# Rows' high parts loaded by converting DMAs, memory loaded last, the opening cut into four pieces

## The chip, the cores and the metric

The kernel runs on the 8 cores of one Trainium2 chip. The cores exchange nothing: each computes one tile of 128 of the 1024 positions, and recomputes what it needs of the tiles before it. The metric is device microseconds of the slowest core. A run's time is a little over the span of its profile, which goes from a core's first instruction to its last.

## The reference

One layer of a streaming encoder on x of 1024 x 1024, f32: a token mixer, cross-attention into 256 memory rows, and a SwiGLU feed-forward, each between two RMS norms. The change lies in the mixer's gated linear attention and in what is loaded beside it:

```python
def gla_mixer(q, k, v, g, a_lr, w_gate_up, b_gate, onorm):
    ...
    loga = jax.nn.log_sigmoid((a_lr @ w_gate_up + b_gate).astype(jnp.float32)) / GATE_TAU
    loga = loga.reshape(B, nc, CHUNK, GLA_HEADS, GLA_DK)
    cum = jnp.cumsum(loga, axis=2)
    cum_end = cum[:, :, -1:]
    k_dec = kc * jnp.exp(cum_end - cum)
    u_c = jnp.einsum('bnchk,bnchv->nbhkv', k_dec, vc)
    a_c = jnp.moveaxis(jnp.exp(cum_end[:, :, 0]), 1, 0)

    def step(state, inp):
        a, u = inp
        state = a[..., None] * state + u
        return state, state
    ...
```

k and a_lr are products of the normed x with slices of w_in. The state that a tile needs is a decayed sum over all tiles before it, so a core goes through up to seven earlier tiles. The other mixer half gates u by a spatial product of the layer-normed sv (gain and bias of 512 each); the attention's keys and values come from RMS-normed memory.

## The kernel before, in words

Every f32 operand is split into a high part in the float32r type and the low remainder, and a product is three TensorE passes (L1181 high x high, L1182, L1183). The high part is ScalarE's copy into a float32r tile (L580 plain, L582 scaled by a column of a norm's gain), the low part VectorE's subtraction (L887, L889). Weights come in slabs of 128 x 2048 (1024 KB): seven raw slots, whose low parts overwrite the raw values, and five slots of high parts. A slab is loaded once the slab seven before it is used up.

The first seven slabs hold no weights but the tiles before the core's own, nearest first, which are called tile 0 to tile 6 here: the first half of such a slab holds the tile turned (its columns, the operand of the keys), the second half the tile as it is (its rows, the operand of the outer products). Slab 7 is the q weights, 8 and 9 v, 10 and 11 the gating sv, 12 and 13 u, and so on to 64 slabs.

The prelude is a pipeline of steps, i = 0 to 10, written out on each engine (loops at L698, L1014, L1360). In step i TensorE multiplies keys i (step 0: the own tile, step i: tile i-1; 24 products of 272 columns in two halves), turns the gate rows (L1222), multiplies gates (L1234) and gate sums (L1257), and from step 4 on adds outer product i-3 (24 products of 256 columns), whose operands are the rows of tile i-4 and the decayed keys kd. Step 8 has the q product in place of keys, steps 9 and 10 v's. ScalarE squares a tile's rows for its norm (L564), makes rstd by Ln and Exp, takes the exponentials and logarithms of the gates, splits high parts, and reads keys from PSUM (L619, L621). In before, the high part of the rows of tile 0 is made in step 3 and those of tiles 1 to 6 in steps 4 to 9 (L719, L728, L743), each a pass of 128 x 1024. VectorE does the low parts, the gates and kd, in an order of its own. GpSimd makes constants, then the short sums of the total gates (L511, L518).

What sets the order: each engine runs its list in order and waits on semaphores, so an instruction that waits holds up all behind it. SyncE issues every load, in the order of L408 to L446: own tile turned, columns and key weights in two halves, tile 0's columns (L416), x_own, tile 1's columns, gate weights, tile 0's rows, then columns and rows in turn, memory after tile 4's columns (L425), turned memory after tile 5's (L427), the spatial weights, then the slabs as slots come free. The two vectors of the layer norm are broadcast by two loads after slab u 0 (L436, L437), behind a wait for memory's squares (L748, steps 4 and 5).

Of the kernel before, what the change touches and what calls it, by code (L numbers as in the profile page):

```python
# [19 lines left out]
F32 = mybir.dt.float32  # L20
# [5 lines left out]
P = 128  # L26
# [19 lines left out]

ORDER = [("x", 7), ("q", 1), ("v", 2), ("sv", 2), ("u", 2), ("g", 2), ("K0", 2), ("wo", 4), ("K1", 2),
# [35 lines left out]
def build(nc, x_tiles, x_own, x_own_t, mem, mem_t, w_ka, columns, weights, w_ffn_c, w_gate, sg_ln_g, sg_ln_b,  # L83
# [12 lines left out]
    MEM_NORM, MEM_TURN = range(4, 4 + MT), range(6, 6 + KT // 2)  # L96
# [5 lines left out]
    with ctx:  # L102
# [26 lines left out]
        early = region(KT * KA * 4 * 2 + 2 * KT * KW * 4)  # L129
        wka_raw = place("wka_raw", [P, KT, KA], F32, early)  # L130
        wka_lo = place("wka_lo", [P, KT, KA], F32R, early)
        wka_hi = place("wka_hi", [P, KT, KA], F32R, early + KT * KA * 4)
        kxT_hi = place("kxT_hi", [P, KT, KW], F32R, early + KT * KA * 8)
        kxT_lo = place("kxT_lo", [P, KT, KW], F32R, early + KT * KA * 8 + KT * KW * 4)
# [10 lines left out]
        actT_at = region(4 * K)  # L145
        actT_raw = place("actT_raw", [P, KT, P], F32, actT_at)
        actT_lo = place("actT_lo", [P, KT, P], F32R, actT_at)
# [53 lines left out]
        ln_rows = place("ln_rows", [P, 2, VW], F32, late)  # L201
# [13 lines left out]
        VECTORS = [("mem", KT), ("mix", KT), ("x", KT), ("ffn", KT), ("onorm", HEADS), ("bsp", HEADS)]  # L215
        cols = sbuf("cols", [P, sum(w for _, w in VECTORS)])
# [47 lines left out]
        def sem(name):  # L264
# [4 lines left out]
        xT_hi_ready, xT_lo_ready, x_hi_ready, x_lo_ready = (sem("xT_hi_ready"), sem("xT_lo_ready"),  # L269
                                                             sem("x_hi_ready"), sem("x_lo_ready"))  # L270
        hi_ready, lo_ready, slab_used = sem("hi_ready"), sem("lo_ready"), sem("slab_used")
        cols_landed, own_landed = sem("cols_landed"), sem("own_landed")
        ownT_landed = [sem(f"ownT_landed{h}") for h in range(2)]
        wka_landed = [sem(f"wka_landed{h}") for h in range(2)]
        rows_landed = [sem(f"rows_landed{s}") for s in range(NPRE)]
        mem_landed, memT_landed, gate_landed, ws_landed = sem("mem_landed"), sem("memT_landed"), sem("gate_landed"), sem("ws_landed")
# [36 lines left out]


# [67 lines left out]
        def _(sp):  # L382
# [73 lines left out]
        def _(pool):  # L456
# [63 lines left out]

            for i in range(1, TILES):
                total(i)
                if i == 4:
                    pool.wait_ge(mem_squared, MT)
                    rsqrt(rstd_mem[:, :], ss_mem[:, :]).then_inc(mem_rstd, 1)
# [18 lines left out]
        def _(act):  # L544
# [8 lines left out]
            def square_tile(i):  # L553
# [8 lines left out]
                if i - 1 in MEM_NORM and i < TILES - 1:  # L562
                    act.wait_ge(mem_squared, i - MEM_NORM[0])
# [111 lines left out]
            for h in range(2):  # L675
                ks = slice(h * KT // 2, (h + 1) * KT // 2)
                act.wait_ge(ownT_landed[h], 16)
                nc.scalar.activation(actT_hi[:, ks, :], actT_raw[:, ks, :], ACT.Copy).then_inc(own_hi_ready, 1)
                if h == 0:
                    act.wait_ge(cols_landed, 16)  # L680
                act.wait_ge(wka_landed[h], 16)
                for k in range(h * KT // 2, (h + 1) * KT // 2):
                    nc.scalar.activation(wka_hi[:, k, :], wka_raw[:, k, :], ACT.Copy,
                                         scale=col["mix"][:, k:k + 1]).then_inc(wka_hi_ready, 1)

            split_to(0)
            square_tile(0)
            rstd_log(0)
            rstd_exp(0)
# [901 lines left out]
```

## Time and profile before

| | |
|---|---|
| median of 3 runs | 298.01 us (297.75 to 298.64) |
| the profiled execution | 298.08 us |
| its span, slowest core | 296.3 us |
| spans of the 8 cores | 295.0 to 296.3 us |
| busy, of the span | TensorE 94%, VectorE 81%, ScalarE 76%, GpSimd 8% |
| HBM read | 79.12 MB, 269 GB/s over the span |

All rows are of core 0, the slowest. PE is TensorE, DVE VectorE, ACT ScalarE, POOL GpSimd, SP SyncE; a q behind an engine's name marks its queue or its issues. Times in the rows are us from the span's start. Ends of matmuls are modelled, so the spacing of their starts tells more than their length.

### The profile page before, as it was taken

To read this page: it belongs to the slowest core of one execution; us is meant where nothing else is said; L and a number is where in the kernel's file an instruction comes from. 1 tells how busy PE (TensorE), PEld (TensorE's weight loads), DVE (VectorE), ACT (ScalarE), POOL (GpSimd) and SP (SyncE) were. 2 spreads that over 40 slices of the span, in tenths; PEclk is the share of its full clock that TensorE was granted. 3 is DMA by queue.
4 is the path that set the end of the run, shared out by engine and by line. 5 is a ranking of instruction groups with operands and counts; after the bars stand their busy time and mean duration, and the time that the engine had idled before them with its cause. 6 is when DMAs were issued, how large, how long until landed. Compare 5 with 4: busy or idle time off the path is not lost.

```text
span 296.3 us, 4368 instructions; the slowest of 8 cores (295.0 to 296.3 us)
## 1 busy us (share of the span) xinstructions
PE 279.8 (94%) x1630; PEld 244.5 (83%) x1630; DVE 239.0 (81%) x323; ACT 225.9 (76%) x361; POOL 22.9 (8%) x50
## 2 busy tenths in 40 slices
PE   4788999999999999999999999999999999999991
PEld 4677899888897799899888789868888888888880
DVE  0647887899978988978987875859999979997923
ACT  2789999988969987759856655669999678886700
POOL 3000215231001200010000000020000000000001
PEclk9999999999999999999999999999999999999997
DMA  6999995445899999998999798999999999999302
GB/s 124 317 321 342 328 322 171 145 142 173 203 294 282 288 310 334 338 336 293 273 245 345 228 282 270 283 332 321 343 332 248 324 346 332 336 338 343 134 0 71
DMA packets 13974, 79.94 MB, mean 270 GB/s; under 512 B 1664, under 2 KB 2048, under 8 KB 6656
## 3 DMA queue, kind: packets, MB, share of 16 engines
q1 hardware_dynamic: 13952, 79.65, 85.8%
q8 instruction: 13, 0.21, 0.3%
q14 instruction: 9, 0.07, 0.1%
HBM read 79.12 MB, written 0.52 MB: 269 GB/s over the span
## 4 chain that ended last, share of the span: by engine, by line
PE 61%; DVE 10%; ACT 4%; DMA 4%; issue 2%; POOL 0%; POOLq 0%; DVEq 0%; ACTq 0%
PE ps L1181 20%; PE ps L1183 19%; PE ps L1182 19%; DMA raw<-in_weights 4%; DVE low L889 4%; PE ps L1344 2%; DVE low L887 1%; ACT high L582 1%; DVE memT_lo L962 1%; DVE res L984 1%; DVE top L1130 0%; ACT junk L660 0%; DVE val_lo L1102 0%; ACT L776 0%; DVE probs L1128 0%
## 5 line engine op out<-in xcount | busy, mean ns | idle before, releaser
L889 DVE SCALAR_TENSOR_TENSOR low<-raw,cols,high 128x512 fp32r<-128x512 f32 (+3 forms) x80 | 71.8, 959 | 7.4 <-ACT high L582 7.4
L887 DVE TENSOR_TENSOR low<-raw,high 128x1024 fp32r<-128x1024 f32 x56 | 66.6, 1227 | 8.4 <-ACT high L580 8.1
L1181 PE MATMUL ps<-high,actT_hi 128*128 128x512 f32 (+1 forms) x184 | 70.1, 381 | 0.2 <-DVE low L889 0.2
L1182 PE MATMUL ps<-high,actT_lo 128*128 128x512 f32 (+1 forms) x184 | 69.2, 376 | 0.0
L582 ACT ACTIVATE high<-raw,cols 128x512 fp32r<-128x512 f32 (+3 forms) x80 | 64.9, 884 | 5.5 <-PE ps L1183 2.9
L580 ACT ACTIVATE high<-raw 128x1024 fp32r<-128x1024 f32 x56 | 56.2, 1052 | 13.8 <-DMA raw<-in_weights 13.6
L1183 PE MATMUL ps<-low,actT_hi 128*128 128x512 f32 (+1 forms) x144 | 54.4, 378 | 0.0
L1181 PEld LDWEIGHTS ps<-high,actT_hi 128*128 128x128 f32 x184 | 34.6, 188 | 7.1 <-issue 0.6
L1182 PEld LDWEIGHTS ps<-high,actT_lo 128*128 128x128 f32 x184 | 34.6, 188 | 5.9
L1183 PEld LDWEIGHTS ps<-low,actT_hi 128*128 128x128 f32 x144 | 27.0, 188 | 5.2
L889 DVE SCALAR_TENSOR_TENSOR low_extra<-raw_extra,cols,high 128x1024 fp32r<-128x1024 f32 (+1 forms) x20 | 22.3, 1173 | 0.3 <-ACT high L582 0.3
L582 ACT ACTIVATE high<-raw_extra,cols 128x1024 fp32r<-128x1024 f32 (+1 forms) x20 | 20.1, 1058 | 1.4 <-PE ps L1183 1.2
L1181 PE MATMUL ps<-wka_hi,high 128*128 128x272 f32 x56 | 17.0, 304 | 1.8 <-DVE low L887 1.8
L1181 PE MATMUL ps<-memT_hi,high 128*128 128x256 f32 x64 | 18.4, 287 | 0.2 <-DVE low L887 0.2
L1183 PE MATMUL ps<-memT_lo,high 128*128 128x256 f32 x64 | 18.1, 283 | 0.0
L1182 PE MATMUL ps<-memT_hi,low 128*128 128x256 f32 x64 | 18.1, 283 | 0.0
L1181 PE MATMUL ps<-kd_hi,high 128*128 128x256 f32 x56 | 17.4, 311 | 0.6 <-DVE kd_lo L969 0.5
L1181 PE MATMUL ps<-high,hT_hi 128*128 128x512 f32 x44 | 17.2, 391 | 0.0
L1182 PE MATMUL ps<-high,hT_lo 128*128 128x512 f32 x44 | 17.1, 389 | 0.0
L1183 PE MATMUL ps<-wka_lo,high 128*128 128x272 f32 x56 | 16.2, 289 | 0.0
L1182 PE MATMUL ps<-wka_hi,low 128*128 128x272 f32 x56 | 16.1, 288 | 0.0
L1183 PE MATMUL ps<-kd_lo,high 128*128 128x256 f32 x56 | 15.8, 282 | 0.0
(209 smaller groups left out, 565.6 us busy)
## 6 DMA issues: line engine op xcount, KB each, us to landing
raw<-in_weights SPq DMA_DIRECT2D x46, 1024.0 KB, 11.4
raw_extra<-in_weights SPq DMA_DIRECT2D x10, 1024.0 KB, 10.8
raw<-in_x_tiles SPq DMA_DIRECT2D x14, 512.0 KB, 16.7
raw_extra<-in_w_ffn_c SPq DMA_DIRECT2D x4, 768.0 KB, 11.8
raw<-in_w_ffn_c SPq DMA_DIRECT2D x4, 768.0 KB, 13.3
wka_raw<-in_w_ka SPq DMA_DIRECT2D x2, 544.0 KB, 7.7
mem_raw<-in_mem SPq DMA_DIRECT2D x1, 1024.0 KB, 20.3
memT_raw<-in_mem_t SPq DMA_DIRECT2D x1, 1024.0 KB, 21.0
```

The source lines that it names most:

```text
L580: ins = nc.scalar.activation(hi_of(s)[:, cs], raw_of(s)[:, cs], ACT.Copy)
L582: ins = nc.scalar.activation(hi_of(s)[:, cs], raw_of(s)[:, cs], ACT.Copy, scale=g)
L887: ins = nc.vector.tensor_tensor(lo_of(s)[:, cs], raw_of(s)[:, cs], hi, ALU.subtract)
L889: ins = nc.vector.scalar_tensor_tensor(out=lo_of(s)[:, cs], in0=raw_of(s)[:, cs], scalar=g, in1=hi, op0=ALU.mult, op1=ALU.subtract)
L962: nc.vector.scalar_tensor_tensor(out=memT_lo[:, k, :], in0=memT_raw[:, k, :], scalar=col["mem"][:, k:k + 1], in1=memT_hi[:, k, :].bitcast( ...
L984: nc.vector.scalar_tensor_tensor(out=res[:, qs], in0=ybuf[:, qs], scalar=rstd_y[:, n:n + 1], in1=res[:, qs], op0=ALU.mult, op1=ALU.add).th ...
L1181: nc.tensor.matmul(dst, fh, mh, start=first, stop=False, skip_group_check=True)
L1182: nc.tensor.matmul(dst, fl, mh, start=False, stop=False, skip_group_check=True)
L1183: return nc.tensor.matmul(dst, fh, ml, start=False, stop=last, skip_group_check=True)
L1344: ins = nc.tensor.transpose(ps[:, TBANK[name][part], k * P:(k + 1) * P], src[:, (first + k) * P:(first + k + 1) * P], ident[:, :])
```

## The change

Four things change, and two follow from them.

1. The high part of the rows of tiles 0 to 6 is no longer made by ScalarE. GpSimd issues a DMA of the same 512 KB from HBM into the float32r tile, which converts on the way, once the raw rows have landed and the slot of the high part is free. The raw rows are still loaded, for the squares and the low parts. These seven issues stand in GpSimd's list between the gate sums.
2. Memory and turned memory are loaded behind all x tiles; memory's squares go from steps 4 and 5 to steps 7 and 8, and its rsqrt on GpSimd behind all gate sums.
3. The opening (columns of the norms, the own tile turned, the key weights) becomes one host-made array in four pieces, each with two key blocks of both operands, the first also with the norms' columns; tile 0's columns come in two halves, each split and waited for by itself. ScalarE reads keys 0 before it splits tile 1's columns. Ten warm-up products become six.
4. The layer norm's two vectors are repeated to 128 rows by the host and come in one load, issued after slab sv 0 in place of u 0.

The diff's core:

```diff
-            for h in range(2):
-                ks = slice(h * KT // 2, (h + 1) * KT // 2)
-                sp.dma_start(actT_raw[:, ks, :], x_own_t[h].rearrange("p (k n) -> p k n", n=P)).then_inc(
-                    ownT_landed[h], 16)
-                if h == 0:
-                    sp.dma_start(cols[:, :], columns).then_inc(cols_landed, 16)
-                sp.dma_start(wka_raw[:, ks, :], w_ka[h].rearrange("p (k n) -> p k n", n=KA)).then_inc(
-                    wka_landed[h], 16)
-            slab(0)
+            first = NCOLS + PIECE
+            sp.dma_start(open_raw[:, 0:first], opening[0:P * first].rearrange("(p n) -> p n", n=first)).then_inc(
+                open_landed[0], 16)
+            for n in range(1, PIECES):
...
+            sp.dma_start(raw_of(0)[:, 0:D // 2], x_tiles[0, 0, :, 0:D // 2]).then_inc(first_landed, 16)
+            sp.dma_start(raw_of(0)[:, D // 2:D], x_tiles[0, 0, :, D // 2:D]).then_inc(slab_landed[0], 16)
             sp.dma_start(res[:, :], x_own).then_inc(own_landed, 16)
...
             for s in range(2, NPRE):
                 slab(s)
                 rows(s - 1)
-                if s == 4:
-                    sp.dma_start(mem_raw[:, :, :], mem.rearrange("(t p) d -> p t d", p=P)).then_inc(mem_landed, 16)
-                elif s == 5:
-                    sp.dma_start(memT_raw[:, :, :], mem_t.rearrange("p (k n) -> p k n", k=KT)).then_inc(memT_landed, 16)
             rows(NPRE - 1)
+            sp.dma_start(memT_raw[:, :, :], mem_t.rearrange("p (k n) -> p k n", k=KT)).then_inc(memT_landed, 16)
+            sp.dma_start(mem_raw[:, :, :], mem.rearrange("(t p) d -> p t d", p=P)).then_inc(mem_landed, 16)
             sp.dma_start(wsT[:, :, :], w_spatial).then_inc(ws_landed, 16)
...
-                if SLABS[s] == ("u", 0):
+                if SLABS[s] == ("sv", 0):
                     sp.wait_ge(mem_squared, MT)
-                    sp.dma_start(ln_rows[:, 0, :], sg_ln_g.broadcast_to([P, VW])).then_inc(ln_landed, 16)
-                    sp.dma_start(ln_rows[:, 1, :], sg_ln_b.broadcast_to([P, VW])).then_inc(ln_landed, 16)
+                    sp.dma_start(ln_rows[:, :, :], ln_vectors.rearrange("p (k n) -> p k n", n=VW)).then_inc(
+                        ln_landed, 16)
...
+            def rounded_rows(s):
+                pool.wait_ge(rows_landed[s], 16)
+                if s >= NH:
+                    pool.wait_ge(slab_used, s - NH + 1)
+                pool.dma_start(hi_of(s)[:, D:2 * D], x_tiles[s, 1]).then_inc(rounded_landed[s], 16)
+
+            rounded_rows(0)
+            rounded_rows(1)
             for i in range(1, TILES):
+                if i + 1 < NPRE:
+                    rounded_rows(i + 1)
                 total(i)
...
-            split_to(0)
+            act.wait_ge(first_landed, 16)
+            nc.scalar.activation(hi_of(0)[:, 0:D // 2], raw_of(0)[:, 0:D // 2], ACT.Copy).then_inc(first_hi, 1)
+            act.wait_ge(slab_landed[0], 16)
+            nc.scalar.activation(hi_of(0)[:, D // 2:D], raw_of(0)[:, D // 2:D], ACT.Copy).then_inc(xT_hi_ready, 1)
+            next_slab[0] = 1
             square_tile(0)
             rstd_log(0)
             rstd_exp(0)
+            read_ka(0)
             split_to(1)
-            read_ka(0)
...
-                if i == OUTER - 1:
-                    split_half(0, 1, x_hi_ready)
...
-                if OUTER <= i < NPRE:
-                    split_half(i - 3, 1, x_hi_ready)
...
-                    if i - 3 < NPRE:
-                        split_half(i - 3, 1, x_hi_ready)
...
             def rows_lo(s):
-                split_half(s, 1, x_hi_ready, s + 1, x_lo_ready)
+                dve.wait_ge(rows_landed[s], 16)
+                split_half(s, 1, rounded_landed[s], 16, x_lo_ready)
...
-            for _ in range(10):
+            for _ in range(6):
```

## Rows read from the trace of the kernel before

**Rows 1.** The page: busy us, share and instructions per engine; GB/s in 40 slices.

```profile
PE 279.8 (94%) x1630; PEld 244.5 (83%) x1630; DVE 239.0 (81%) x323; ACT 225.9 (76%) x361; POOL 22.9 (8%) x50
...
GB/s 124 317 321 342 328 322 171 145 142 173 203 294 282 288 310 334 338 336 293 273 245 345 228 282 270 283 332 321 343 332 248 324 346 332 336 338 343 134 0 71
```

**Rows 2.** Stretches: length, PE, PEld, DVE, ACT, POOL busy, PEclk, DMA share, GB/s.

```profile
10.00:15.00 5.00, 4.34 (x24) 4.08 (x23) 3.96 (x8) 3.92 (x8) 0.00 (x0) 1.00 1.00 315
15.00:20.00 5.00, 3.84 (x28) 3.60 (x29) 2.29 (x5) 4.62 (x11) 0.00 (x0) 1.00 1.01 337
20.00:25.00 5.00, 4.47 (x36) 4.26 (x35) 2.82 (x7) 4.27 (x12) 0.00 (x0) 1.00 1.02 328
...
30.00:35.00 5.00, 4.38 (x32) 3.83 (x30) 4.71 (x11) 4.64 (x12) 1.65 (x3) 1.00 1.01 337
...
40.00:45.00 5.00, 5.00 (x41) 4.95 (x41) 4.29 (x8) 4.87 (x14) 0.73 (x1) 1.00 0.95 308
...
55.00:60.00 5.00, 4.76 (x36) 4.29 (x35) 5.00 (x14) 5.00 (x14) 0.27 (x1) 1.00 0.34 80
```

**Rows 3.** The chain of waits, in order of time: start us, us, what.

```profile
55.87 0.22 DVE a_rows L915
...
67.74 0.42 DVE kd_lo L969
...
68.21 0.39 PE ps L1181
```

**Rows 4.** Loads of tile 0's columns and of the q slab: issue, and landing.

```profile
L396 SPq DMA_DIRECT2D raw<-in_x_tiles x1: 431/431/431, 3.1 to 3.1; - x1
...
DMA to landing us min/median/max: 10.0/10.0/10.0
...
L402 SPq DMA_DIRECT2D raw<-in_weights x1: 327/327/327, 37.4 to 37.4; - x1
...
DMA to landing us min/median/max: 9.1/9.1/9.1
```

**Rows 5.** Timeline of PE, 9 to 34 us: start us, us, what, idle before.

```profile
9.69 0.57 PE L1181 MATMUL ps<-wka_hi,actT_hi 128*128 128x272 f32 x1 [1.27 <-DVE wka_lo L995]
...
15.53 0.39 PE L1181 MATMUL ps<-wka_hi,high 128*128 128x272 f32 x1 [1.19 <-DVE low L887]
...
19.55 0.39 PE L1181 MATMUL ps<-wka_hi,high 128*128 128x272 f32 x1 [0.62 <-DVE low L887]
...
33.55 0.39 PE L1181 MATMUL ps<-kd_hi,high 128*128 128x256 f32 x1 [0.24 <-DVE kd_lo L969]
```

**Rows 6.** Timeline of ACT, 14 to 31 us.

```profile
14.66 1.06 ACT L564 ACTIVATE sq_junk<-res 128x1024 f32<-128x1024 f32 x1 [0.44 <-DMA res<-in_x_own]
...
22.36 1.06 ACT L564 ACTIVATE sq_junk<-raw 128x1024 f32<-128x1024 f32 x1 [0.60 <-DMA raw<-in_x_tiles]
...
26.21 1.06 ACT L564 ACTIVATE sq_junk<-raw 128x1024 f32<-128x1024 f32 x1
...
28.92 1.99 ACT L580 ACTIVATE high<-raw 128x1024 fp32r<-128x1024 f32 x2
```

**Rows 7.** Timeline of DVE, 30 to 60 us.

```profile
30.00 1.23 DVE L887 TENSOR_TENSOR low<-raw,high 128x1024 fp32r<-128x1024 f32 x1 [0.53 <-ACT high L580]
...
59.18 0.47 DVE L954 SCALAR_TENSOR_TENSOR kd<-k_sb,rstd,e_sb 128x256 f32<-128x256 f32 x1
```

**Rows 8.** Timeline of ACT, 53 to 59 us, steps 7 and 8.

```profile
53.39 1.69 ACT L582 ACTIVATE high<-raw,cols 128x256 fp32r<-128x256 f32 x4
...
55.16 0.45 ACT L621 ACTIVATE k_sb<-ps,rstd 128x256 f32<-128x256 f32 x1
...
58.07 0.36 ACT L637 ACTIVATE e_sb<-ps 128x256 f32<-128x256 f32 x1
```

**Rows 9.** Stretches of one microsecond in the opening, columns as in rows 2.

```profile
3.00:4.00 1.00, 0.22 (x1) 0.22 (x2) 0.00 (x0) 0.42 (x1) 0.55 (x6) 1.00 0.93 93
...
8.00:9.00 1.00, 0.42 (x2) 0.12 (x1) 0.00 (x0) 0.52 (x2) 0.00 (x0) 1.00 1.24 382
```

More of the change, by code:

```diff
@@ L44 @@
 EXTRA = 4
+VECTORS = [("mem", 8), ("mix", 8), ("x", 8), ("ffn", 8), ("onorm", HEADS), ("bsp", HEADS)]
+NCOLS = sum(w for _, w in VECTORS)
+PIECES = 4
+PIECE = 2 * (P + KA)
 ORDER = [("x", 7), ("q", 1), ("v", 2), ("sv", 2), ("u", 2), ("g", 2), ("K0", 2), ("wo", 4), ("K1", 2),
@@ L80, in width, with build @@
     return 2 * HC if SLABS[s][0] == "C" else SW
-def build(nc, x_tiles, x_own, x_own_t, mem, mem_t, w_ka, columns, weights, w_ffn_c, w_gate, sg_ln_g, sg_ln_b,
+def build(nc, x_tiles, x_own, opening, mem, mem_t, weights, w_ffn_c, w_gate, ln_vectors,
           w_spatial, norm_mix_post, norm_x_post, norm_ffn_post, out):
@@ L94, in build @@
     QUARTERS = 4
-    MEM_NORM, MEM_TURN = range(4, 4 + MT), range(6, 6 + KT // 2)
+    MEM_NORM, MEM_TURN = range(7, 7 + MT), range(6, 6 + KT // 2)
     SQUARED_AHEAD = (1, 2, 3, TILES - 1)
@@ L200, in build @@
         oqT = sbuf("oqT", [P, 2, P])
-        ln_rows = place("ln_rows", [P, 2, VW], F32, late)
+        ln_rows = place("ln_rows", [P, 2, VW], F32, late + 4 * K)
         ident = sbuf("ident", [P, P])
@@ L673, in _ @@
                                                                act_func_set_id=EXP_LN_TABLES))
[L675 to L683, printed above, removed]
-                                         scale=col["mix"][:, k:k + 1]).then_inc(wka_hi_ready, 1)
-            split_to(0)
+            for n in range(PIECES):
+                act.wait_ge(open_landed[n], 16)
+                nc.scalar.activation(actT_hi[:, 2 * n:2 * n + 2, :], open_x(n), ACT.Copy).then_inc(own_hi_ready, 1)
+                for k in range(2 * n, 2 * n + 2):
+                    nc.scalar.activation(wka_hi[:, k, :], open_wka(k), ACT.Copy,
+                                         scale=col["mix"][:, k:k + 1]).then_inc(wka_hi_ready, 1)
+            act.wait_ge(first_landed, 16)
[3 more added lines that the diff above has]
+            next_slab[0] = 1
             square_tile(0)
@@ L985, in post_norm @@
                                                    in1=res[:, qs], op0=ALU.mult, op1=ALU.add).then_inc(x_ready, 1)
-            for h in range(2):
-                ks = slice(h * KT // 2, (h + 1) * KT // 2)
-                dve.wait_ge(own_hi_ready, h + 1)
-                nc.vector.tensor_tensor(actT_lo[:, ks, :], actT_raw[:, ks, :], actT_hi[:, ks, :].bitcast(F32),
+            for n in range(PIECES):
+                ks = slice(2 * n, 2 * n + 2)
+                dve.wait_ge(own_hi_ready, n + 1)
+                nc.vector.tensor_tensor(actT_lo[:, ks, :], open_x(n), actT_hi[:, ks, :].bitcast(F32),
                                         ALU.subtract).then_inc(own_lo_ready, 1)
-                for k in range(h * KT // 2, (h + 1) * KT // 2):
+                for k in range(2 * n, 2 * n + 2):
                     dve.wait_ge(wka_hi_ready, k + 1)
-                    nc.vector.scalar_tensor_tensor(out=wka_lo[:, k, :], in0=wka_raw[:, k, :],
+                    nc.vector.scalar_tensor_tensor(out=wka_lo[:, k, :], in0=open_wka(k),
                                                    scalar=col["mix"][:, k:k + 1], in1=wka_hi[:, k, :].bitcast(F32),
@@ L1558 @@
     shared = {
-        "mem": inputs["mem"][0], "mem_t": slabs(inputs["mem"][0].T, KT)[0], "w_ka": slabs(np.concatenate([k, a], axis=1), KT // 2), "columns": columns,
+        "mem": inputs["mem"][0], "mem_t": slabs(inputs["mem"][0].T, KT)[0],
         "weights": weights, "w_ffn_c": slabs(gate_up(2 * D, 2 * D + HC), 1), "w_gate": w_gate,
-        "sg_ln_g": inputs["sg_ln_g"], "sg_ln_b": inputs["sg_ln_b"],
+        "ln_vectors": np.tile(np.concatenate([inputs["sg_ln_g"].reshape(-1), inputs["sg_ln_b"].reshape(-1)]), (P, 1)),
         "w_spatial": inputs["w_spatial"][0].transpose(2, 0, 1), "norm_mix_post": inputs["norm_mix_post"],
@@ L1568, in turned, with opening @@
         return tile.reshape(P, KT, P).transpose(2, 1, 0).reshape(P, D)
+    w_ka = np.concatenate([k, a], axis=1).reshape(KT, P, KA)
+    def opening(tile):
+        own = tile.reshape(P, KT, P).transpose(1, 2, 0)
+        pieces = [np.concatenate([own[2 * n], own[2 * n + 1], w_ka[2 * n], w_ka[2 * n + 1]], axis=1)
+                  for n in range(PIECES)]
+        pieces[0] = np.concatenate([columns, pieces[0]], axis=1)
+        return np.concatenate([piece.reshape(-1) for piece in pieces])
     tiles = x.reshape(CORES, P, D)
@@ L1578 @@
         maps.append(dict(shared, x_tiles=before, x_own=np.ascontiguousarray(tiles[c]),
-                         x_own_t=np.ascontiguousarray(
-                             turned(tiles[c]).reshape(P, 2, D // 2).transpose(1, 0, 2))))
+                         opening=opening(tiles[c])))
     nc = bacc.Bacc("TRN2", target_bir_lowering=False, num_devices=CORES)
-    names = ["x_tiles", "x_own", "x_own_t", "mem", "mem_t", "w_ka", "columns", "weights", "w_ffn_c", "w_gate",
-             "sg_ln_g", "sg_ln_b", "w_spatial", "norm_mix_post", "norm_x_post", "norm_ffn_post"]
+    names = ["x_tiles", "x_own", "opening", "mem", "mem_t", "weights", "w_ffn_c", "w_gate",
+             "ln_vectors", "w_spatial", "norm_mix_post", "norm_x_post", "norm_ffn_post"]
     args = [nc.dram_tensor("in_" + name, maps[0][name].shape, mybir.dt.from_np(maps[0][name].dtype),
```

67 lines of the change are left out of this document (40 added, 27 removed).

## The prediction

> **What bounds the kernel now.** I read the page first, then the stretches, the chain of waits, and the timelines of the first 60 us. TensorE is busy 279.8 of 296.3 us [rows 1]: a gain has to come out of its few idle pieces, and a wait that opens a hole before them is paid in full. The part that the change touches is the prelude, some 0 to 86 us, in which the tiles of x pass through keys, gates and outer products. In it three resources are short in turn. Up to 45 us it is the DMA queue: its 16 engines are busy 0.95 to 1.02 of the time and move 308 to 337 GB/s [rows 2], and in the whole run no slice of the page does better than 346 [rows 1]. ScalarE joins in, busy 4.87 of 5 us at 40 and all 5 at 55, where VectorE is full too [rows 2]. The chain of waits says the same for the end of the prelude: it runs through VectorE, from the gate rows at 55.87 over the split of the q slab to the low part of the decayed keys at 67.74, which lets TensorE start the sixth outer product at 68.21 [rows 3]. From there TensorE is packed to 86 us, and the rest is the same slab pipeline as ever. So whatever the change does to the time at which VectorE gets to 55.87 is what the kernel's end moves by, unless the change alters what follows; it does not.
>
> **The change part by part.**
>
> *The opening.* The same bytes come in another cut. In front of x tile 0's columns lay 1620 KB (256 + 20 + 544 + 256 + 544); now 420 + 3 x 400, again 1620. Half a slab of columns more makes 2132 KB, with x_own 2644, with tile 1's columns 3156, as before. Since the queue is the limit, each of these lands when it did: tile 0 at 3.1 + 10.0 = 13.1 us [rows 4]. TensorE gains at first. It waited 1.27 us for its first product at 9.69 and 1.19 us for tile 0's low part at 15.53 [rows 5]; with operands in four pieces and tile 0 in halves, keys of tile 0 can start at about 13.9 (its halves land near 12.2 and 13.1; each takes half a ScalarE pass and half a VectorE pass, 0.5 and 0.6 us). But ScalarE then waits for the same landings: x_own at 14.66, tile 1's rows at 22.36, idle before each [rows 6]. The gate norm of step 0 still begins at 14.66, and reading keys 0 now comes ahead of tile 1's split, so that split ends at about 18.0, not 17.4. VectorE had begun tile 1's low part only at 18.3, so keys of tile 1 start 0.2 us earlier than 19.55 [rows 5] and the rest of the lead is lost. I take 0. Four warm-up products less lie in front of a wait that remains; 0. Should TensorE's first products run slower for it, that falls before waits of 1.19 and 0.62 us [rows 5], which absorb most of it; 0 to 0.5.
>
> *Rows' high parts.* Seven ScalarE passes of 1.04 us go: one in step 3 (the second of the pair at 28.92 [rows 6]), one each in steps 4 to 9. In steps 4 to 6 TensorE has no hole left, so they hide there. In step 3 it counts: VectorE was idle 0.53 us for it at 30.00 [rows 7], and TensorE 0.24 us ahead of the first outer product at 33.55 [rows 5], with smaller pieces between; the pass is worth at most its 0.95 us (1.99 for the pair, less 1.04). After 55 us VectorE is the limit and its work stays, so ScalarE's relief gives nothing.
>
> *What comes in their place.* Seven transfers of 512 KB issued by GpSimd, 3584 KB in all. The trace has no transfer of that kind and no second data queue. Issuing costs GpSimd time that it has: it is busy 22.9 us of the whole run [rows 1]. Its sums now stand behind the waits for rows; with 2 MB of memory gone from ahead of them, the rows of tiles 3 to 6 land, by the count below, at about 33, 37, 41 and 44 us, near or ahead of the sums behind them; 0 to 0.5.
>
> *The queue.* All seven are issued before the q slab has landed: the last waits for the second outer product and the fourth gate total, about 48 us. The q slab lies last in SyncE's queue, behind memory and spatial weights, whose place ahead of it does not change. It landed at 37.4 + 9.1 = 46.5, and ScalarE came to it at 53.39 [rows 4, 8]: 6.9 us of slack. From tile 0 to q, 10624 KB took 33.4 us, 326 GB/s (KB of 1024 bytes); the four stretches with the engines' share at 1.00 or more moved 315 to 337, mean 329 [rows 2]. Now 14208 KB lie between. At 330 GB/s that is 44.1 us, so q lands at 57.2. The bounds: at 346, the best slice, 55.1; at 315, the slowest full stretch, 59.3. I take 330 since it is the full rate of this very stretch.
>
> *In the Trainium skill, the page DMA: Bandwidth & Descriptors (section "Issuing engines are not separate DMA queues") says that transfers started by sync, scalar or gpsimd end on the same 16 engines and interleave. By that rule the 3584 KB come wholly on top, as in the sum; were it not so, the sum would be the first rival's. No run here shows it.*
>
> *What hangs on q.* ScalarE stands at q's first half (1.69 us), and queued behind it are the reading of keys 7, q's second half and step 8's decays. Keys 7 were read by 55.61, 2.22 us after 53.39 [rows 8]; now at 57.2 + 2.22 = 59.4. VectorE takes the gate rows from them; it came there at 55.87, 0.26 us after they were ready [rows 3, 8], so it now comes 3.8 - 0.26 = 3.5 us late, TensorE's turn of the gate rows and the q product stand behind it, and from then on VectorE's row is as full as before.
>
> *Memory.* Its two squares (1.06 + 0.2 us) leave steps 5 and 6, where TensorE is packed, for steps 7 and 8, where a rows pass of 1.04 went: 0.2 us more in each, under VectorE's cover (the decays of step 8 were ready at 58.43 and taken at 59.18 [rows 7, 8]); without that cover 0.4. Transposed memory, 11392 KB after tile 0 with six rounded loads among them, lands at 48.5 us, and ScalarE wants it three instructions before 53.39; 0. SyncE now waits for these squares ahead of the second gating slab, which itself waits for the fifth outer product; 0 to 0.5.
>
> *The norm rows.* One load of 512 KB in place of two of 256 KB, earlier by two slabs and with the same bytes, wanted long after; 0.
>
> The sum: +3.5 us, against the profiled execution's own 298.08 us (span 296.3 and 1.8 around it), which stands 0.07 over the median of 298.01. Forecast 301.6 us. A difference under 0.3%, 0.9 us, can't be told from none here.
>
> **Rivals.**
>
> 1. *The queue keeps up, and the kernel is faster.* It decides at 14208 KB in 53.39 - 13.1 = 40.3 us, 361 GB/s. For it: one microsecond, 8 to 9, shows 382 GB/s [rows 9], and a second queue may fill what one leaves. Against it: no slice passes 346. Then the 0.95 us of step 3 is what remains: 297.1 us. The Trainium skill, DMA: Bandwidth & Descriptors (section "Specifications"), puts the limit of HBM at about 358 GB/s for a core; by that, an estimate, q would be 0.4 us late and the time about 298.2.
>
> 2. *The opening's slow stretch goes.* From 3 to 4 us only 93 GB/s arrive at a share of 0.93 [rows 9], and the two microseconds behind it look alike. If the new cut avoids this (three microseconds at 315 in place of 110 GB/s, 615 KB, worth 1.95 us), every landing moves up, q to 55.3: late by 1.9, less 0.26: 299.7 us. For it: the slow packets are those of the keys' weights, which are cut anew. Against it: the same bytes at the same moment.
>
> 3. *Only the first steps suffer.* A rounded load is 1.6 us of the queue, and two lie ahead of tile 2's rows, which by the count above then land at 27.8. ScalarE squared them at 26.21 [rows 6], so it is 1.6 us late; less the 0.95 of step 3, plus 0.35 for tile 0's low rows, which now stand ahead of a gate that is wanted, the first outer product (33.55) starts 1.0 us late. If q is in time all the same, that is the whole: 299.1 us.
>
> 4. *A converting transfer costs twice a plain one, or is served last.* Then 3584 KB more in the queue's time, 11.1 us: 312.7 us. Served last, tile 0's high rows would come near 46 us where VectorE wants them at 30.00: worse still. Nothing in the trace speaks for it, nothing excludes it.
>
> 5. *The change doesn't take the work off ScalarE.* It can't be: the passes are gone from its list.
>
> **How the numbers follow.** The forecast's case, q late by 2 to 6 us, gets 0.50; its bounds are 299.6 (346 GB/s) and 303.7 (315). Rival 1 gets 0.24, rival 2 0.10, rival 3 0.08, rival 4 0.08. The range leaves out rival 4 and the outermost of rival 1 and of the first case, under 0.2 in all: 297.0 to 303.7. Slower by over 0.9 us: the first case, 0.07 of rival 2, 0.05 of rival 3 and rival 4, 0.70. Faster: two thirds of rival 1, whose 297.1 lies at the edge, 0.16. The same: what is left, 0.14. The first case holds half of all, and its own range is 299.6 to 303.7.
>
> **What would show it.** In the changed profile: DMA share at 1.0 past 45 us, to about 57; the q slab landing between 55 and 59, 18 to 20 us after its issue near 38; ScalarE idle 2 to 6 us in front of its first q pass, put down to that transfer; VectorE's gate rows of step 7 near 59.4; TensorE idle 2 to 3 us between the fourth outer product and q; all later rows the same at that distance. The opening right: keys 1 start before 14.5 and keys 2 near 19.4. It is wrong if ScalarE reaches q and finds it landed, if the rounded loads take far from 1.6 us of the engines' time each, or if the hole is made up before 86 us, which would mean that VectorE's row was not the limit.

## The result and the profile after

The changed kernel takes 308.57 us in the median of 9 runs, the kernel before beside it 298.03 (10 runs): a ratio of 1.0354, with a 95% interval of 1.0339 to 1.0368, so 10.5 us slower. The prediction was slower by 3.6. (Executions in which the cores of a die ran at a lower granted clock, one in each of the two medians, are left out of this ratio and of every one below.) The profiled execution spans 306.5 us on its slowest core, core 1; the other cores lie at 305.7 to 306.4.

The page of the changed kernel, with its slices and its DMA queues, answers to [rows 1]:

```profile
PE 283.8 (93%) x1622; PEld 245.3 (80%) x1622; DVE 238.6 (78%) x326; ACT 221.5 (72%) x357; POOL 25.7 (8%) x57
...
PEclk9979999959999999999999999999999999999997
...
GB/s 181 297 325 316 334 324 333 312 182 165 181 220 252 280 329 339 329 341 304 221 307 346 134 271 321 290 323 330 331 329 362 326 312 334 329 347 284 2 0 68
...
q0 software_dynamic: 1008, 3.67, 3.6%
```

The converting loads have a queue of their own, q0, with 3.67 MB; their packets took 3.6% of the 16 engines' span, 1.6 us for each of the seven, as the prediction had it. TensorE is busy 4.0 us longer although it does no more products, and its granted clock falls to a half in one slice, from 61 to 69 us. Stretches of it, columns as in [rows 2]:

```profile
20.00:25.00 5.00, 5.00 (x31) 5.00 (x30) 2.75 (x6) 4.66 (x12) 0.55 (x1) 0.68 1.02 318
...
50.00:55.00 5.00, 5.00 (x41) 4.95 (x41) 3.25 (x8) 1.38 (x4) 1.46 (x2) 1.00 1.05 326
55.00:60.00 5.00, 1.24 (x11) 1.03 (x9) 0.00 (x0) 0.60 (x2) 0.00 (x0) 1.00 0.98 306
60.00:65.00 5.00, 1.78 (x7) 1.52 (x8) 3.26 (x9) 5.00 (x15) 0.00 (x0) 0.58 0.95 320
65.00:70.00 5.00, 5.00 (x34) 5.00 (x34) 3.83 (x10) 5.00 (x12) 2.24 (x2) 0.74 0.12 49
```

From 55 to 60 us VectorE does nothing at all, ScalarE 0.60 us of work, TensorE 1.24, and the DMA engines are full: all three wait for a transfer. Before, VectorE was busy 5.00 of these 5 us [rows 2]. The clock is also low from 20 to 25 us: 0.50 from 20 to 23, after an idle 1.53 us of TensorE ahead of 18.60. The prediction allowed 0 to 0.5 us for slower products in the opening; the first outer product comes earlier all the same, as shown below.

The transfer that all wait for at 55 us is the q slab. Its load, and who waited for it, answer to [rows 4]:

```profile
L415 SPq DMA_DIRECT2D raw<-in_weights x1: 327/327/327, 36.7 to 36.7; - x1
...
  ACT high L603: 8.0, 1
...
DMA to landing us min/median/max: 22.7/22.7/22.7
```

It lands at 59.4, against 46.5 before. What the core moved from the landing of tile 0's second half to there:

```profile
12.70:59.40 46.70, 41.14 (x299) 39.08 (x297) 30.20 (x58) 32.44 (x83) 11.15 (x16) 0.96 1.02 323
```

ScalarE's timeline at that place answers to [rows 8]:

```profile
50.98 0.40 ACT L652 ACTIVATE za<-za 128x256 f32<-128x256 f32 x1
59.40 1.70 ACT L603 ACTIVATE high<-raw,open_raw 128x256 fp32r<-128x256 f32 x4 [8.02 <-DMA raw<-in_weights]
...
61.18 0.46 ACT L642 ACTIVATE k_sb<-ps,rstd 128x256 f32<-128x256 f32 x1
```

ScalarE is done with all else at 51.4, 2.0 us ahead of the kernel before, and only waits the longer for it. VectorE's gate rows follow from the reading of the keys:

```profile
61.74 0.23 DVE L929 SCALAR_TENSOR_TENSOR a_rows<-ps,rstd,a_rows 128x16 fp32r<-128x16 f32 x1 [7.07 <-ACT k_sb L642]
```

They stood at 55.87 [rows 3]: 5.9 us later. TensorE's timeline, in the same form as [rows 5], shows the opening, the hole, and what comes behind it:

```profile
13.44 0.39 PE L1201 MATMUL ps<-wka_hi,high 128*128 128x272 f32 x1 [0.16 <-DVE low L1022]
...
18.60 0.39 PE L1201 MATMUL ps<-wka_hi,high 128*128 128x272 f32 x1 [1.53 <-DVE low L901]
...
32.86 0.39 PE L1201 MATMUL ps<-kd_hi,high 128*128 128x256 f32 x1 [0.27 <-DVE kd_lo L983]
...
62.02 0.48 PE L1245 MATMUL ps<-ident,a_rows 128*128 128x128 f32 x1 [5.78 <-DVE a_rows L929]
63.70 0.55 PE L1201 MATMUL ps<-high,actT_hi 128*128 128x256 f32 x1 [1.19 <-DVE low L903]
64.05 0.41 PE L1202 MATMUL ps<-high,actT_lo 128*128 128x256 f32 x1
64.26 0.41 PE L1203 MATMUL ps<-low,actT_hi 128*128 128x256 f32 x1
...
67.64 0.28 PE L1201 MATMUL ps<-high,actT_hi 128*128 128x256 f32 x1
67.76 0.28 PE L1202 MATMUL ps<-high,actT_lo 128*128 128x256 f32 x1
...
74.92 0.39 PE L1201 MATMUL ps<-kd_hi,high 128*128 128x256 f32 x1
```

The first outer product starts at 32.86, 0.7 us earlier than before; the q product's first pass at 63.70. Its products then start 0.21 us apart until 67.6, where the clock is back, and 0.12 apart from there. The sixth outer product stands at 74.92, against 68.21 [rows 3]: 6.7 us late. The span is 10.2 us longer. So 3.5 us are lost between 75 us and the end, where TensorE has almost no idle time in either kernel. They show only in the spacing of the products. Eleven starts in a row in a packed stretch of 512-column products, first the kernel before, then the changed one (first and last of the eleven):

```profile
212.68 0.39 PE L1183 MATMUL ps<-low_extra,actT_hi 128*128 128x512 f32 x1
...
214.95 0.39 PE L1181 MATMUL ps<-high,actT_hi 128*128 128x512 f32 x1
```

```profile
212.79 0.39 PE L1203 MATMUL ps<-low,actT_hi 128*128 128x512 f32 x1
...
215.12 0.39 PE L1201 MATMUL ps<-high,actT_hi 128*128 128x512 f32 x1
```

Ten steps take 2.27 us before and 2.33 after: 227 and 233 ns each, at a granted clock of 1.00 in both. Some 700 such products lie behind 75 us in the trace (156 + 156 + 124 + 32 with actT, the rest with turned memory and hT); 5 to 6 ns each are 3.5 to 4.2 us. The modelled lengths, 0.39 us, tell nothing of it.

### The profile page after: what moved, and what is told of

It is laid out like the page before. It is cut to its first block, busy times and chain, and to the rows that moved or that the text cites. A ratio compares the mean times of both kernels' runs of the same rounds, so it can differ in the third digit from the quotient of the medians.

```text
span 306.5 us, 4366 instructions; the slowest of 8 cores (305.7 to 306.5 us)
## 1 busy us (share of the span) xinstructions
PE 283.8 (93%) x1622; PEld 245.3 (80%) x1622; DVE 238.6 (78%) x326; ACT 221.5 (72%) x357; POOL 25.7 (8%) x57
## 3 DMA queue, kind: packets, MB, share of 16 engines
q0 software_dynamic: 1008, 3.67, 3.6%
## 4 chain that ended last, share of the span: by engine, by line
PE 70%; DMA 14%; DVE 6%; ACT 4%; SPq 3%; issue 2%; POOL 0%; POOLq 0%; DVEq 0%; ACTq 0%
PE ps L1201 23%; PE ps L1202 22%; PE ps L1203 22%; DMA raw<-in_weights 7%; DMA raw<-in_x_tiles 6%; DVE low L903 3%; PE ps L1367 2%; ACT high L603 2%; SPq L419 1%; SPq L409 1%; DVE res L998 1%; DVE low L901 1%; ACT junk L681 0%; ACT L790 0%; SPq L427 0%
## 5 line engine op out<-in xcount | busy, mean ns | idle before, releaser
L903 DVE SCALAR_TENSOR_TENSOR low<-raw,open_raw,high 128x512 fp32r<-128x512 f32 (+3 forms) x80 | 71.8, 959 | 8.3 <-ACT high L603 8.2
L603 ACT ACTIVATE high<-raw,open_raw 128x512 fp32r<-128x512 f32 (+3 forms) x80 | 65.2, 884 | 14.4 <-DMA raw<-in_weights 10.7
L1201 PE MATMUL ps<-high,actT_hi 128*128 128x512 f32 (+1 forms) x184 | 71.7, 389 | 1.2 <-DVE low L903 1.2
L1202 PE MATMUL ps<-high,actT_lo 128*128 128x512 f32 (+1 forms) x184 | 70.8, 385 | 0.0
L901 DVE TENSOR_TENSOR low<-raw,high 128x1024 fp32r<-128x1024 f32 x55 | 65.6, 1236 | 4.6 <-ACT high L601 4.5
L1203 PE MATMUL ps<-low,actT_hi 128*128 128x512 f32 (+1 forms) x144 | 55.7, 387 | 0.0
L601 ACT ACTIVATE high<-raw 128x1024 fp32r<-128x1024 f32 x48 | 48.0, 1054 | 8.9 <-DMA raw<-in_weights 6.1
L903 DVE SCALAR_TENSOR_TENSOR low_extra<-raw_extra,open_raw,high 128x1024 fp32r<-128x1024 f32 (+1 forms) x20 | 22.4, 1174 | 0.5 <-ACT high L603 0.3
L603 ACT ACTIVATE high<-raw_extra,open_raw 128x1024 fp32r<-128x1024 f32 (+1 forms) x20 | 20.1, 1058 | 1.5 <-PE ps L1203 1.5
L515 POOL TENSOR_SCALAR var<-ss_y 128x1 f32<-128x1 f32 x3 | 0.9, 301 | 181.2 <-ACT junk L681 181.2
```

The lines of the kernel that those rows point to most:

```text
L515: link(pool.tensor_scalar(v, src, other, EPS, ALU.add, ALU.add))
L601: ins = nc.scalar.activation(hi_of(s)[:, cs], raw_of(s)[:, cs], ACT.Copy)
L603: ins = nc.scalar.activation(hi_of(s)[:, cs], raw_of(s)[:, cs], ACT.Copy, scale=g)
L901: ins = nc.vector.tensor_tensor(lo_of(s)[:, cs], raw_of(s)[:, cs], hi, ALU.subtract)
L903: ins = nc.vector.scalar_tensor_tensor(out=lo_of(s)[:, cs], in0=raw_of(s)[:, cs], scalar=g, in1=hi, op0=ALU.mult, op1=ALU.subtract)
L1201: nc.tensor.matmul(dst, fh, mh, start=first, stop=False, skip_group_check=True)
```

## The experiments

Three losses were thus to be told apart: the wait for q, the clock behind it, and the slower products. What differs for the last in the program is only where the tiles lie. The opening's array holds the norms' columns, 160 bytes of each partition, ahead of the key weights, and the region of the key weights has 32 KB where it had 33. So actT (the turned activations, the stationary operand of most later products) and all tiles allocated behind it lie 864 bytes nearer to the front than before, which is 160 less 1024.

**The place of the tiles, in the changed kernel.**

```diff
+        region(K - NCOLS * 4)
         cols_at = region(NCOLS * 4)
```

> The changed kernel with 864 unused bytes ahead of the norms' columns, so that the key weights, actT and all behind them lie at the offsets of the kernel before, and not 160 bytes further. Theory (place): the products of 512 columns, which start 232 to 237 ns apart in the changed kernel and 227 in the one before, come at 227 again; some 580 of them gain 5 to 7 ns, 3.0 to 4.0 us: about 305.2 us against 308.6. The q slab still lands near 59.4 and ScalarE still waits 8 us for it. Rival (the spacing comes from something else, the traffic or the program): 308.6, spacing 232 to 237 as it was.

With the 864 bytes actT and all behind it lie exactly where the kernel before has them; the key weights lie 1024 bytes further.

Measured: 306.9 us, ratio 1.0272 (1.0237 to 1.0306), against 1.0354 without the bytes. The median core of a die comes down from 306.1 and 306.2 us to 302.4 and 302.9. Eleven starts:

```profile
212.76 0.39 PE L1203 MATMUL ps<-high,actT_lo 128*128 128x512 f32 x1
...
215.03 0.39 PE L1204 MATMUL ps<-low,actT_hi 128*128 128x512 f32 x1
```

2.27 us again, and ScalarE still waits 7.4 us for q. The place of the tiles was a cause. The time gained 2.4 us by the ratios, less than the 3.4 expected, while the die medians gained 3.2 to 3.7: the cores lie further apart in this run (301.4 to 304.1), and the time is that of the slowest.

**The place, in the kernel before.**

```diff
+        region(160)
         early = region(KT * KA * 4 * 2 + 2 * KT * KW * 4)
```

> The kernel before with 160 unused bytes behind the high slots, so that the key weights, actT and all behind them lie where the changed kernel has them; nothing else is changed. Theory (place): products of 512 columns 232 to 237 ns apart, 301.0 to 301.8 us. Rival (place does nothing): 298.0 us, 227 ns.

Here actT and all behind it lie 160 bytes further than before, 1024 bytes from where the changed kernel has them.

Measured: 303.0 and 303.4 us, ratio 1.0159 (1.0125 to 1.0193); the die medians rise from 295.6 and 295.3 to 299.0 and 298.4.

```profile
212.66 0.39 PE L1183 MATMUL ps<-high,actT_lo 128*128 128x512 f32 x1
...
214.99 0.39 PE L1184 MATMUL ps<-low_extra,actT_hi 128*128 128x512 f32 x1
```

2.33 us: unused bytes alone make the products slow. The 3.1 to 3.4 us of the medians fit the theory; the slowest core stands 2.5 us above the next one, and why that one does is not shown.

**Which places, and whose.** Two more runs of the kernel before with 64 and with 256 unused bytes, and one (of the kernel without converting loads and with its tiles in place, further below) with 160 bytes behind actT, so that actT stays and memory and hT move.

> The kernel before with 64 unused bytes behind the high slots in place of 160. If only offsets that are no multiple of 64 bytes are slow (160 is 2.5 times 64): products of 512 columns 227 ns apart, 298.0. If every shift from a multiple of 1024 is slow: 232 to 237 ns, 301 to 303.

> The kernel before with 256 unused bytes behind the high slots. If the places must be multiples of 128 or 256 bytes: 227 ns and 298.0. If a larger step is asked (512 or 1024): 231 to 237 ns, 301 to 302.

> The aligned run with ScalarE's rows with 160 unused bytes behind actT, so that actT, the key weights and the extra slabs stay, and x_own, memory and all behind them move by 160 bytes. If a product is slow by the place of its own stationary tile: those with actT stay at 227 ns, those with turned memory and hT as the stationary tile go to 231 to 237 ns, some 120 products, about 0.7 us. If any shifted tile slows every product: all at 232 or more, 301.

Eleven starts each with 64 bytes, with 256 bytes, and, in the third kernel, with turned memory and with actT as the stationary tile:

```profile
212.79 0.39 PE L1182 MATMUL ps<-high,actT_hi 128*128 128x512 f32 x1
...
215.12 0.40 PE L1183 MATMUL ps<-high,actT_lo 128*128 128x512 f32 x1
```

```profile
212.62 0.39 PE L1183 MATMUL ps<-high,actT_lo 128*128 128x512 f32 x1
...
214.88 0.39 PE L1184 MATMUL ps<-low_extra,actT_hi 128*128 128x512 f32 x1
```

```profile
156.15 0.40 PE L1207 MATMUL ps<-high,memT_lo 128*128 128x512 f32 x1
...
158.49 0.39 PE L1208 MATMUL ps<-low,memT_hi 128*128 128x512 f32 x1
...
212.75 0.39 PE L1206 MATMUL ps<-high,actT_hi 128*128 128x512 f32 x1
...
215.01 0.39 PE L1207 MATMUL ps<-high,actT_lo 128*128 128x512 f32 x1
```

64 bytes are as bad as 160 (2.33 us; 301.7 us in one run), 256 cost nothing (2.26 us; 298.2). The third kernel took 298.8 us in one run. In it ten steps with the shifted stationary tile take 2.34 us, with the unshifted one 2.26, in one and the same run; the moving tiles, high and low, had not moved in either. So it is the stationary tile's own place that sets the spacing. 128 bytes were not tried.

**No converting loads.** ScalarE makes the rows' high parts again, all else of the change stays, the shifted places too.

```diff
-            rounded_rows(0)
-            rounded_rows(1)
...
+                if i == OUTER - 1:
+                    split_half(0, 1, x_hi_ready)
...
+                if OUTER <= i < NPRE:
+                    split_half(i - 3, 1, x_hi_ready)
...
-                dve.wait_ge(rows_landed[s], 16)
-                split_half(s, 1, rounded_landed[s], 16, x_lo_ready)
+                split_half(s, 1, x_hi_ready, s + 1, x_lo_ready)
```

> The changed kernel without the seven converting loads: ScalarE makes the high parts of the rows again, at the places of the kernel before; opening, memory's place and norm rows stay as changed. Theory (the bytes in front of q): q lands near 48 (59.4 less 3584 KB at 315 to 330 GB/s), ScalarE finds it landed, TensorE has no hole of 6 us at 56 and its clock stays up in 60 to 68; the spacing of 227 to 234 ns stays worse: 298.0, less some 1 us of the new opening, plus 3.3 for the place: 299.5 to 301. Rival (memory behind all tiles or the new opening costs by itself): 302 or more, with a wait near 50 us on memory or on tile columns.

Measured: 301.2 and 301.4 us against 298.1 to 299.0 beside it. The load of q:

```profile
L416 SPq DMA_DIRECT2D raw<-in_weights x1: 327/327/327, 36.8 to 36.8; - x1
...
DMA to landing us min/median/max: 9.6/9.6/9.6
```

It lands at 46.4 and nobody waits for it; the products are still 232 ns apart. With the 864 bytes added:

> The run with ScalarE's rows (memory late, new opening, norm rows as changed) with the 864 unused bytes of the aligned run: everything of the change but the converting loads and the shifted places. Theory: products of 512 columns at 227 ns; the 3.2 to 3.5 us of the place go from 301.3, so 297.4 to 298.1, within 0.3% of the kernel before. Rival (the new opening is worth what its first keys gain, 1 us or more): 297.0 or less. Rival (memory behind all tiles costs): 299 or more.

Ratio 1.0005 (0.9990 to 1.0019): the same as before. Memory behind all tiles, the new opening and the host's norm rows together cost nothing and bring nothing that this interval, 0.6 us to either side, could show.

**Plain loads in place of converting ones.** The kernel without converting loads, and GpSimd loads the same rows once more, without conversion, into a spare place at the same points of its list (a load that nothing reads). They are issued within 1.1 us of the converting ones.

```diff
+        spare = place("spare", [P, 3, D], F32, early)
...
-                pool.dma_start(hi_of(s)[:, D:2 * D], x_tiles[s, 1]).then_inc(rounded_landed[s], 16)
+                if s >= 3:
+                    pool.wait_ge(rounded_landed[s - 3], 16)
+                pool.dma_start(spare[:, s % 3, :], x_tiles[s, 1]).then_inc(rounded_landed[s], 16)
```

> As the run with ScalarE's rows, and GpSimd also loads the rows a second time into a spare place, with plain f32 loads of the same 512 KB at the same points of its list; nothing reads them. Theory (the bytes in front of q): q lands at 59 to 60 as with converting loads and the time is within 1 us of the changed kernel, 308 to 309.5. Rival (converting makes a transfer dearer): q lands by 56 and the time is 302 to 305.

Measured: 308.9 us twice, ratio 1.0350 (1.0318 to 1.0382), as the changed kernel's 1.0354. The load of q:

```profile
L417 SPq DMA_DIRECT2D raw<-in_weights x1: 328/328/328, 36.4 to 36.4; - x1
...
  ACT high L610: 6.8, 1
...
DMA to landing us min/median/max: 22.9/22.9/22.9
```

59.3, as with conversion: it is the extra bytes, and converting them delays q no further. (The packets of the second queue took 3.2% of the 16 engines' span here, 3.6% with conversion.) ScalarE, which does the seven passes here, waits 1.2 us less for it, and the time is the same: what the change took off ScalarE it gave to this wait.

**The clock.** The aligned kernel with 26 products whose results nobody uses, on TensorE while it waits for q.

```diff
+                if i == TILES:
+                    for _ in range(26):
+                        nc.tensor.matmul(ps[:, 7, KW:KW + P], later[:, :], ident[:, :], start=True, stop=True)
```

> The aligned run with 26 products of 128 columns (0.21 us each, results unused) on TensorE while it waits for q. Theory (part of the loss is the clock): the granted clock stays at 1.0 in 58 to 70, the 24 products of q start 0.12 apart and not 0.21, and 1.2 to 1.9 us come back: 304.3 to 305.4 against 306 to 306.9 of the aligned run. Rival (VectorE sets the pace behind q, the slow products are hidden): no change, 306.

Measured: 304.1 us, ratio 1.0204 (1.0189 to 1.0219), against 1.0272 without them: 2.0 us back. The stretches:

```profile
60.00:65.00 5.00, 3.66 (x31) 3.46 (x31) 3.73 (x11) 5.00 (x15) 0.00 (x0) 1.00 0.96 311
65.00:70.00 5.00, 4.70 (x36) 4.27 (x36) 4.97 (x11) 5.00 (x12) 2.24 (x2) 1.00 0.21 88
```

The granted clock stays at 1.00, and q's products start 0.12 us apart. So the clock was part of the loss.

**Memory behind q.** Can what is left of the gain be kept? The aligned kernel with converting loads, and turned memory, memory and spatial weights loaded behind the first sv slab; their splits and squares were put behind the keys' turned products.

> The aligned run with its seven converting loads kept, and turned memory, memory and spatial weights (2304 KB) loaded behind q, v and the first sv slab; their splits and squares move behind the keys' turned products, the norm rows behind u 1. Theory (bytes in front of q): 11904 KB lie between tile 0 and q, at 310 to 330 GB/s q lands at 49.6 to 52.1; ScalarE, ready at 51.4, waits under 1 us, TensorE has no hole at 56 and keeps its clock; what taking the passes off ScalarE and the new opening give, 0.9 to 1.2 us at 55, is then kept: 296.6 to 297.3. Rival (converting loads cost more than the bytes in front of q): 299 or more. Rival (the moved memory work delays the key slabs at 103): 298 to 300, with a wait of TensorE there.

Ratio 1.0146 (1.0124 to 1.0167): the wait for q is gone (it lands at 47.4) and the time is not what was expected. On core 0 TensorE starts the sixth outer product at 65.65, 2.6 us ahead of [rows 3]; then two new waits, both shown on the profiled core 5:

```profile
35.79 0.67 PE L1281 MATMUL ps<-loga,later_and_total 128*128 128x256 f32 x2 [1.91 <-POOL loga L531]
...
89.13 1.13 PE L1438 MATMUL ps<-v_sb,kdec_own 64*64 64x128 f32 x16 [3.08 <-ACT v_sb L776]
```

The second is on all eight cores: ScalarE's copy of v stood behind the moved splits of memory, which was my misplacement. The first is on this core alone, and shows the danger in GpSimd's list:

```profile
32.71 0.58 POOL L539 DMA_DIRECT2D high<-in_x_tiles  x1 [3.94 <-DMA raw<-in_x_tiles]
...
34.93 0.71 POOL L531 TENSOR_TENSOR loga<-row_sums,row_gates 1x256 f32<-1x256 f32 x1
```

GpSimd stood 3.94 us at the issue of tile 3's converting load, since that tile's rows came late on this core, and the gate sum that TensorE needs stood behind it. The time lies in the range of the first rival, 299 or more, but by these waits: the mean of the cores is 3.1 us above the kernel before, and the last run below, with the same converting loads, takes as long as the kernel before.

**Reordered.** Turned memory right behind q, memory and spatial weights behind v 1, the gate sums ahead of the converting loads of tiles 3 to 6.

```diff
+                if SLABS[s] == ("q", 0):
+                    sp.dma_start(memT_raw[:, :, :], mem_t.rearrange("p (k n) -> p k n", k=KT)).then_inc(memT_landed, 16)
+                elif SLABS[s] == ("v", 1):
...
-                if i + 1 < NPRE:
-                    rounded_rows(i + 1)
+                if i == 1:
+                    rounded_rows(2)
                 total(i)
+                if 1 < i < NPRE - 1:
+                    rounded_rows(i + 1)
```

> The aligned run, converting loads kept, with turned memory loaded right behind q, memory and spatial weights behind v 1, memory's squares in steps 9 and 10, the norm rows behind u 0 as before the change, and GpSimd's gate sums ahead of the converting loads of tiles 3 to 6. Theory: q lands at 47 to 51 and nobody waits for it; the 2.5 us by which the run with memory behind q led the kernel before at 68 us are kept, since nothing is moved behind the keys' turned products any more: 295.3 to 296.5, faster than both kernels. Rival (sv 0 or v, now behind memory, come late, or VectorE's memory work takes the lead back): 297.5 to 299, with TensorE waiting between 60 and 90 us.

Ratio 1.0075 (1.0050 to 1.0101); the cores lie 294.5 to 298.2 apart. Now turned memory came too late: it landed at 52.2 on core 1, ScalarE stood at it with q already there, and TensorE waited 1.6 and 1.5 us ahead of 53.9 on cores 0 and 1, and not at all on core 2, where it landed 2 us earlier. In the last run its splits stand at the end of the steps:

> The reordered run, in which turned memory landed at 52.2 and was wanted 2 us earlier; here its splits stand at the end of steps 7 to 10 on ScalarE and on VectorE, behind the reading of the keys and the split of the step's slab. Theory: q lands at 48 to 49, turned memory at 52 and is wanted at 55 or later; TensorE has no hole at 52 and carries its lead of 1.1 us at 55 through the rest, as VectorE is full from there on: 296.5 to 297.3, under the kernel before by more than 0.3%. Rival (VectorE's row, full from 55 to 80, or a late sv slab takes the lead back): 297.7 to 298.4, the same as before. Rival (GpSimd's waits in front of the gate sums on single cores): above 298.4 with cores 1 us apart.

Ratio 0.9997 (0.9984 to 1.0011). Nobody waits for q or for turned memory any more, and q's product starts 1.2 to 2.0 us ahead of the kernel before, core by core in the two profiles. VectorE takes 0.7 us of this back on every core before the keys' turned products at 79 us; 0.5 to 1.3 us are left there, and still at 102 us. The rest goes far behind the prelude. On the slowest core, core 6:

```profile
59.15 0.39 PE L1205 MATMUL ps<-kd_hi,high 128*128 128x256 f32 x1 [0.76 <-DVE kd_lo L987]
...
159.52 2.01 ACT L605 ACTIVATE high<-raw 128x1024 fp32r<-128x1024 f32 x2 [4.01 <-DMA raw<-in_weights]
...
169.91 1.09 PE L1371 MATMUL ps<-ident,probs 128*128 128x128 f32 x8 [1.29 <-DVE probs L1160]
```

The first wait is for VectorE. The last is too, but VectorE's rows there begin behind ScalarE's split of a weight slab, which waited 4.01 us for its load. The chain that ended last runs through this load, in the kernel before (first, on its core 0) as in this one:

```profile
147.17 12.62 DMA raw<-in_weights
```

```profile
145.82 13.68 DMA raw<-in_weights
```

On cores 1 and 6, the two that end last, the lead turns into 0.3 and 0.8 us of lag at that place; on cores 0 and 4 it lasts to the end, 1.6 us. The time is that of the slowest core. Each profile is one execution, and no run moved this load.

None of the twelve kernels beats the kernel before.

## Why the prediction was wrong, point by point

In ratios to the kernel before, each times 298.0 us: the changed kernel +10.5; with its tiles in place +8.1; with the clock kept as well +6.1; without the converting loads, tiles in place, +0.1. So the place of the tiles cost 2.4 us (3.2 to 3.7 by the die medians), the clock 2.0, and the converting loads, through the late q slab, 6.0. By the mean of all cores in place of the slowest the three are 2.9, 1.6 and 5.5: each share is known to about half a microsecond.

*The queue and what hangs on q* (predicted 57.2, 3.8 us late, 3.5 at the end): the mechanism was right, with the DMA engines full past 55 and ScalarE idle in front of q's first pass; its sizes were not. q landed 22.7 us after its issue, not 18 to 20, and ScalarE stood idle 8.0 us, not 2 to 6. The rate was nearly right: from the landing of tile 0's second half, 3.1 + 9.6 = 12.7, to 59.4 the core moved 323 GB/s, not 330, which is 0.9 us. The count failed: 323 GB/s over 46.7 us are some 14730 KB, and the prediction counted 14208. The other 520 KB, 1.7 us, must be for the most part of the slabs behind q, the next of which was issued at 43.2 us: the queue began on them before q was whole. In the kernel before, 324 GB/s over its 33.4 us gave the count within 1%. With tile 0 there 0.4 us sooner q was 2.2 us later than forecast. Put into the prediction's own sum, a landing at 59.4 gives 303.8 us; the 4.8 us beyond that belong to the step below, 4.4 of them by the ratios. The part of ScalarE's list up to q came 2.0 us earlier, and this moved nothing. VectorE's gate rows came 5.9 us late, not 3.5, and 6.0 us is what the runs put down to the loads at the end. The sentence from the Trainium skill, DMA: Bandwidth & Descriptors (section "Issuing engines are not separate DMA queues"), that all issuers' transfers share the same 16 engines, is borne out: 3584 KB issued by GpSimd delay SyncE's q slab from 46.4 to 59.3 without conversion and to 59.4 with it.

*"From there TensorE is packed to 86 us, and the rest is the same slab pipeline as ever"*: this is the step that failed, twice over. Where an idle TensorE was foreseen for 2 to 3 us, it stood idle 5.8 and 1.2 us with one short product between, and its clock fell to the lower of its two levels, 1.2 GHz: the first 17 of q's 24 products ran 0.21 us apart. The prediction had no term for it; it cost 2.0 us. And the later products were not the same: each has the same shape, and takes 5 to 6 ns more, 2.4 us by the ratios and 3.2 to 3.7 by the die medians.

*The opening, "the same bytes come in another cut; I take 0"*: for the times of its landings that holds, keys of tile 0 start at 13.44 (13.9 predicted), tile 1's at 18.60 (19.35), and with all tiles in place the whole of it is worth nothing. But the cut also moved tiles in SBUF, and that the 0 did not look at. The operands' offsets stood in the diff (the norms' columns went in front of the key weights, into a region that became 1 KB smaller); no view of the profile before could have given the price, though a nonzero bound belonged there.

*Rows' high parts* (at most 0.95 us in step 3, nothing later): ScalarE's relief and the opening together gave 0.7 us at the first outer product and 1.2 at 55 us, more than "nothing later"; whatever was gained there ended in front of q, and in the last run, with no wait for q, it did not reach the end. VectorE was the limit up to 79 us, as predicted, and took 0.7 us of it; on the cores that end last the rest went at the weight slabs' landings, of which the prediction said nothing.

*GpSimd's issues* (0 to 0.5): in the changed kernel's profiled core that holds; on another core of another order it cost TensorE 1.9 us. *Memory and the norm rows* (0 to 0.5): nothing that can be seen, as the 1.0005 shows.

*The rivals.* The first three, all faster than the forecast, fell: the queue did not keep up (rival 1 needed 361 GB/s, the stretch gave 323), the new cut brought tile 0 in only 0.4 us earlier (12.7 against 13.1), and q was not in time. Rival 4 had a size nearer to the result, 312.7, by a mechanism that the plain loads exclude. The place of the tiles, a quarter to a third of the loss, was in none of them.

## What to carry to other kernels

A transfer that saves an engine a pass is paid by whatever is last in the queue at that time; count the bytes in front of the first slab that somebody waits for, and leave room for those that are issued behind it while it waits, here some 520 KB. A hole in TensorE can cost more than its length, here 2.0 us behind 7 us of idling, so a predicted wait of several microseconds needs a term for the clock behind it. A lead won in one stage has to be followed through every later wait before it counts. When an edit moves allocations, compare the tiles' offsets before and after, and look at the start-to-start spacing of equal products: here 160 bytes of columns in front of the key weights cost about half as much as the wait that was being looked for.

## What the runs showed of the hardware

The spacing of 512-column float32r products depends on where their stationary tile lies: 226 to 227 ns at the places of the kernel before and 256 bytes further, 232 to 234 ns at 64 and 160 bytes further and at 864 bytes nearer, at a granted clock of 1.00 in all of them and, in the third kernel, with the same moving tiles. What in the place sets it is not shown. The Trainium skill, SBUF — State Buffer (section "Operand start alignment"), asks that an operand start at a multiple of its element size, and calls this a matter of legality, not speed. All places here keep that rule (64 and 160 are multiples of 4), and the runs show that legal places differ by about 3%. Seven loads that convert f32 to float32r delayed the slab behind them no more than plain ones: q at 59.4 with conversion and 59.3 without.
